# One-hot rows of the expert gate matrix: from VectorE compares to a TensorE difference and two ScalarE functions

## The edit

The compare for b leaves VectorE. A row of -b of each token stays token-major in bf16 (nbTM). For each group of four tokens, one 512-column matmul of nbTM with stretched identity columns puts -b of each pick beside each of the four 128-wide stretches, and a second one, of ones and the row 0..127, adds the column number. ScalarE takes the absolute value into SBUF and then relu(1 - 2|d|), which is one where the numbers agree and zero elsewhere; that is Rb4. This runs one group ahead. The compare for a stays on VectorE, but Lb has two buffers in place of four. GT is moved out of PSUM by ScalarE in even groups and by VectorE in odd ones. The transpose that made bT is gone.

```diff
-        bT = sb("bT", [128, TB], F32)
         gT = sb("gT", [128, TB], F32)
-        Lb = sb("Lb", [128, 4, 128], BF16)
-        Rb = sb("Rb", [128, 4, 128], BF16)
+        Lb = sb("Lb", [128, 2, 128], BF16)
+        Rb4 = sb("Rb4", [128, 2, 4, 128], BF16)
+        nbTM = sb("nbTM", [128, 2, 128], BF16)
+        onesrow = sb("onesrow", [1, 128], BF16)
...
+                S.op('dve', lambda e: e.tensor_scalar(out=nbTM[:, tt, :], in0=breal.rearrange("p h k -> p (h k)"), scalar1=-1.0, scalar2=None, op0=ALU.mult))
...
-                    for (srcv, dstv) in [(areal, aT), (breal, bT), (gate, gT)]:
+                    for (srcv, dstv) in [(areal, aT), (gate, gT)]:
...
         def gbuild(b):
-            psm = None
-            for t in range(TB):
-                ls = t % 4
-                S.op('dve', lambda e: e.tensor_scalar(out=Rb[:, ls, :], in0=iota_b[:], scalar1=bT[:, t:t + 1], scalar2=None, op0=ALU.is_equal))
-                S.op('dve', lambda e: e.tensor_scalar(out=Lb[:, ls, :], in0=iota_b[:], scalar1=aT[:, t:t + 1], scalar2=gT[:, t:t + 1],
-                                                      op0=ALU.is_equal, op1=ALU.mult))
-                if t % 4 == 0:
-                    psm = bankA[t // 4 % 4]
-                mm(psm[:, (t % 4) * 128:(t % 4 + 1) * 128], Rb[:, ls, :], Lb[:, ls, :], True, True, signal=True)
-                if t % 4 == 3:
-                    t0 = t - 3
-                    S.op('act', A(out=GT[:, t0:t0 + 4, :], in_=psm[:, :].rearrange("p (t c) -> p t c", t=4), func=AF.Copy))
+            absd = RA[:, 0:1024].rearrange("p (s n) -> p s n", s=2)
+
+            def d_stage(g):
+                t0 = 4 * g
+                tt, tl = t0 // 128, t0 % 128
+                pd = bankA[g % 2]
+                mm(pd[:, :], nbTM[:, tt, :], identb[:, tl:tl + 4].unsqueeze(2).to_broadcast([128, 4, 128]), True, False)
+                mm(pd[:, :], onesrow[0:1, :], iota_b[0:1, :].unsqueeze(1).to_broadcast([1, 4, 128]), False, True, signal=True)
+                S.op('act', A(out=absd[:, g % 2, :], in_=pd[:, :], func=AF.Abs))
+                S.op('act', A(out=Rb4[:, g % 2].rearrange("p t c -> p (t c)"), in_=absd[:, g % 2, :], func=AF.Relu, scale=-2.0, bias=1.0))
+
+            def g_stage(g):
+                t0 = 4 * g
+                pg = bankA[2 + g % 2]
+                for t in range(4):
+                    tk = t0 + t
+                    ls = tk % 2
+                    S.op('dve', lambda e: e.tensor_scalar(out=Lb[:, ls, :], in0=iota_b[:], scalar1=aT[:, tk:tk + 1], scalar2=gT[:, tk:tk + 1],
+                                                          op0=ALU.is_equal, op1=ALU.mult))
+                    mm(pg[:, t * 128:(t + 1) * 128], Rb4[:, g % 2, t, :], Lb[:, ls, :], True, True, signal=True)
+                src = pg[:, :].rearrange("p (t c) -> p t c", t=4)
+                if g % 2 == 0:
+                    S.op('act', A(out=GT[:, t0:t0 + 4, :], in_=src, func=AF.Copy))
+                else:
+                    S.op('dve', lambda e: e.tensor_copy(out=GT[:, t0:t0 + 4, :], in_=src))
+
+            d_stage(0)
+            for g in range(64):
+                if g + 1 < 64:
+                    d_stage(g + 1)
+                g_stage(g)
```

More of the change, by code:

```diff
@@ L408, in build_nc @@
         S.op('dve', lambda e: e.memset(ap=epst[:], constant=EPS))
+        S.op('dve', lambda e: e.memset(ap=onesrow[:], constant=1.0))
         S.op('act', A(out=cact_f[:], in_=col("c", 0, 8), func=AF.Silu), deps=[e_setup])
```

## The program it belongs to

```python
s1 = jnp.einsum('chk,nk->chn', q[..., :PEER_HALF_DIM], keys_1)
s2 = jnp.einsum('chk,nk->chn', q[..., PEER_HALF_DIM:], keys_2)
v1, i1 = lax.top_k(s1, PEER_TOPK_HALF)
v2, i2 = lax.top_k(s2, PEER_TOPK_HALF)
cand = (v1[..., :, None] + v2[..., None, :]).reshape(PEER_CHUNK, PEER_HEADS, -1)
cand_idx = (i1[..., :, None] * N_KEYS + i2[..., None, :]).reshape(PEER_CHUNK, PEER_HEADS, -1)
top_s, pos = lax.top_k(cand, PEER_TOPK)
experts = jnp.take_along_axis(cand_idx, pos, axis=-1)
gate = jax.nn.softmax(top_s.astype(jnp.float32), axis=-1).astype(hc.dtype)
act = jax.nn.gelu(jnp.einsum('chkd,cd->chk', jnp.take(expert_u, experts, axis=0), hc))
return jnp.einsum('chk,chkd->cd', gate * act, jnp.take(expert_v, experts, axis=0))
```

## Where the time went without the edit

| quantity | value |
|---|---|
| median of 3 runs | 8995.23 us (8938.32 to 9013.1) |
| the profiled execution, its own time | 8829.98 us |
| its span, slowest core | 8828.7 us |
| spans of the 8 cores | 8791.9 to 8828.7 us |
| mean granted TensorE clock of the slowest core | 0.847 |
| PE busy | 6592.2 us (75%) |
| DVE busy | 5550.3 us (63%) |
| ACT busy | 2838.2 us (32%) |
| chain that ended last, by engine | PE 40%, DVE 26%, issue 15%, ACT 9%, DMA 8% |

### Profiler output for the unedited kernel

One profiled execution on the slowest core, in us unless ns is written; L12 is line 12 of the kernel. 1 busy time (PEld: TensorE's weight loads), 2 busy tenths in 40 slices (PEclk: granted clock), 3 DMA queues, 4 the chain that ended last, 5 costly groups with the idle time before them and its releaser, 6 DMA issues.

```text
span 8828.7 us, 164946 instructions; the slowest of 8 cores (8791.9 to 8828.7 us)
## 1 busy us (share of the span) xinstructions
PE 6592.2 (75%) x40296; PEld 3975.9 (45%) x40296; DVE 5550.3 (63%) x21465; ACT 2838.2 (32%) x5225; POOL 48.9 (1%) x96
## 2 busy tenths in 40 slices
PE   4366568787777878778787777878777787877879
PEld 3143235354444535545354454535445353554535
DVE  2833466847666585666838576584766748576683
ACT  1232142342423324242342424234242332424222
POOL 0000000000000000000000000000000000000000
PEclk8578779799797978979798897979979798897979
DMA  9379945355353544535355353535535354453537
GB/s 201 72 174 221 220 139 191 126 191 201 120 196 120 200 149 168 205 119 187 115 202 181 131 204 123 193 134 182 210 115 196 118 203 153 162 208 120 191 118 270
DMA packets 207513, 1484.96 MB, mean 168 GB/s; under 512 B 22512, under 2 KB 22512, under 8 KB 30864
## 3 DMA queue, kind: packets, MB, share of 16 engines
q1 hardware_dynamic: 184320, 1342.26, 42.0%
q0 software_dynamic: 13248, 96.47, 7.1%
q10 hardware_dynamic: 9040, 35.69, 1.1%
HBM read 1470.14 MB, written 100.66 MB: 178 GB/s over the span
## 4 chain that ended last, share of the span: by engine, by line
PE 40%; DVE 26%; issue 15%; ACT 9%; DMA 8%; DVEq 1%; ACTq 0%; SPq 0%; POOL 0%; POOLq 0%
PE bankA L150 29%; DVE RA L150 12%; PE accB L150 11%; DVE Rb L150 6%; ACT L150 5%; DMA ring<-wsrc 4%; DVE Wt L150 4%; ACT RA L150 3%; DVE Lb L150 3%; DMA ring<-wscr 1%; ACT ga L150 1%; DVEq L92 1%; DMA wscr<-ring 1%; DMA ring<-adaw 1%; DVE xbuf L150 1%
## 5 line engine op out<-in xcount | busy, mean ns | idle before, releaser
L150 PE MATMUL bankA<-hTb,ring 128*128 128x256 bf16 x22016 | 2954.0, 284 | 187.7 <-ACT RA L150 103.6
L150 DVE TENSOR_TENSOR Wt<-ga,Rbig 128x256 bf16<-128x256 bf16 x2048 | 1212.0, 592 | 2643.3 <-ACT ga L150 2582.3
L150 PE MATMUL accB<-ring,Wt 128*128 128x512 bf16 x8192 | 2240.4, 398 | 820.2 <-DVE Wt L150 649.0
L150 PEld LDWEIGHTS bankA<-hTb,ring 128*128 128x128 bf16 x22016 | 2208.7, 102 | 923.2 <-issue 297.3
L150 ACT ACTIVATE ga<-bankA 128x256 bf16<-128x256 f32 x2048 | 782.1, 383 | 3597.8 <-PE bankA L150 2658.6
L150 PE MATMUL bankA<-Lb,Rb 128*128 128x128 bf16 x4096 | 1084.9, 265 | 646.1 <-DVE Rb L150 376.1
L150 PEld LDWEIGHTS accB<-ring,Wt 128*128 128x128 bf16 x8192 | 750.8, 100 | 1634.8 <-issue 1130.2
L150 DVE TENSOR_SCALAR Lb<-iota_b,aT,gT 128x128 bf16<-128x128 bf16 x4096 | 1272.1, 311 | 0.0
L150 DVE TENSOR_SCALAR Rb<-iota_b,bT 128x128 bf16<-128x128 bf16 x4096 | 1024.9, 250 | 0.0
L150 PEld LDWEIGHTS bankA<-Lb,Rb 128*128 128x128 bf16 x4096 | 425.9, 104 | 1309.7 <-issue 1308.9
L150 ACT ACTIVATE Rbig<-bankA 128x512 bf16<-128x512 f32 x1024 | 608.1, 597 | 1013.2 <-PE bankA L150 929.1
(11 more groups left out here) (65 smaller groups left out, 2465.2 us busy)
## 6 DMA issues: line engine op xcount, KB each, us to landing
ring<-wscr SPq DMA_DIRECT2D x1200, 1024.0 KB, 5.8
ring<-wsrc POOLq DMA_DIRECT2D x80, 1024.0 KB, 28.7
wscr<-ring SPq DMA_DIRECT2D x80, 1024.0 KB, 16.1
xbuf<-x ACTq DMA_DIRECT2D x16, 1024.0 KB, 4.8
out<-xbuf ACTq DMA_DIRECT2D x16, 1024.0 KB, 4.0
ring<-adaw POOLq DMA_DIRECT2D x12, 1024.0 KB, 30.7
rows_bc<-rows ACTq DMA_DIRECT2D x1, 1536.0 KB, 13.7
smallp_sb<-smallp ACTq DMA_DIRECT2D x1, 416.5 KB, 4.2
```

Source lines behind the costliest of these rows:

```text
L150: ins = getattr(self.engs[eng], name)(*args, **kw)
```

## Expected

The prediction took the Lb round trip through TensorE, with difference matmuls and odd evictions, to bound the gate build: 2.05 us a group against 1.55, 510 us more, 470 after clock; 9,465 us, between 9,180 and 9,680.

## Timing with the edit

Run time went up by 11.0%.

With the change the kernel takes 9855.83 us (median of 10 runs, 9741.36 to 9894.97). The kernel before, measured beside it, takes 8946.8 us (10 runs, 8829.46 to 9026.51). The medians are about 910 us apart. They count every run, while the ratio of 1.1097 (95% interval 1.1022 to 1.1173) leaves out the slow ones, in which one die took over 1% longer than the other at a lower granted clock or the time was over 1.5% above the fastest, so it isn't the quotient of the medians (1.102). The two profiled executions have spans of 9755.2 and 8828.7 us, 926 us apart.

What follows compares the result with a forecast made beforehand.

Steps and rivals of the forecast that it cites:

- VectorE-bound: Gate build before the change: VectorE busy all the time, 1.55 us a group, 1,590 us in 16 blocks, all on the path.
- the removed Rb: Gate build: the Rb write that the change removes takes 0.17 us of VectorE by the starts.
- its new lower bound: Gate build: VectorE alone would need 1.2 us a group on average, evictions included; not expected to be reached.
- that trip: Gate build: Lb write, weight load, matmul and back to VectorE, 0.8 us for two tokens, 1.6 a group.
- two 512-column difference matmuls: Between groups in TensorE's order: 0.43 us each at 1.2 GHz, about 0.3 us a group not hidden.
- 1.5 us of work a group: ScalarE in the gate build: 1.5 us of work a group, so it doesn't bind.
- the term for VectorE's eviction in odd groups: Starts after the last matmul and delays the next Lb: about 0.7 us, partly hidden by the difference matmuls.
- a clock that the added columns might raise: Gate build: a higher clock shortens matmuls and takes some back, so 510 us more becomes 470.
- the 510 us of the prediction's sum: Gate build: 2.05 us a group on average in place of 1.55, over 64 groups and 16 blocks, 510 us more.

## Afterwards

### Why the prediction was right about the direction and wrong about the size

The main cause of the measured 910 us: the change takes work from an engine that was full, but at the same time cuts Lb from four buffers to two and puts new work into the order of TensorE and VectorE. The gate build becomes a chain of round trips from VectorE to TensorE and back, with that new work on the way. A group of four tokens goes from 1.54 to 2.37 us; 0.826 us x 64 groups x 16 blocks is 846 us. With four buffers put back alone, a group takes 1.79 us and the gate builds of a core 1,898 in place of 2,492 us: 594 us, two thirds of the loss, go away. The buffers do this only together with the new work, for two in the kernel before cost 251 us. Of the rest, about 250 us are new work that doesn't fit under the old period even with four buffers: TensorE is then busy for 94% of the stage (65.57 of 70 us), and with its difference matmuls left out as well a group takes 1.59 us. The last 73 us are a late start of each block's gate build.

Step by step:

- The prediction took the stage of the kernel before as VectorE-bound, and as wholly on the path. Right: VectorE was busy for 40.00 of 40 us there, and 919 of the 926 us between the two profiled spans lie in it.
- It put the removed Rb at 0.17 us a token and said that VectorE wouldn't reach its new lower bound, because two Lb buffers make it wait for a matmul. Right: VectorE is idle for 831.4 us before Lb writes.
- It sized that trip, from one Lb write to the one two tokens later, at 0.8 us. Nearly right: 0.83 in the changed kernel. In the kernel before with two buffers it was 0.84 and 0.94, and a group took 1.79 us.
- It let the two 512-column difference matmuls add 0.3 us to each group. Right in the sum, wrong in place: they add 0.58 us to the odd group, and nothing to the even one, for there VectorE's eviction hides them. With them left out after the first two groups of a block, a group took 2.09 in place of 2.37 us.
- It gave ScalarE 1.5 us of work a group and said that it doesn't bind. Right: ScalarE is busy for 44.71 of 70 us, and with all evictions moved to it a group took 2.25 us, less than 2.37.
- The step that failed is the term for VectorE's eviction in odd groups: "about 0.7 us, of which the matmuls of the difference hide a part", put into the sum as 0.3 us net. It is the other way round. The eviction must wait for the last product (1.05 us after the last pair of Lb) and then holds VectorE for 0.61, 0.83 us more than a plain trip, and it is the difference matmuls that vanish behind it. That is 0.53 us missing for two groups, 270 us in all; the trips, 0.03 us too short each, are another 60. Where 1.9 us was forecast for an even and 2.2 for an odd group, 1.66 and 3.07 were measured. With all evictions given back to ScalarE, a group took 2.25 us: the term goes and one pair of difference matmuls comes out from behind it (4.48 us for two groups, from 4.73).
- A cost was missed: at the start of a block, abs of group 0 stands on ScalarE's queue behind a load of tokens that waits for the output store. The first group took 7.5 us in 14 of 16 blocks. Issuing that load after the gate build brought it to 3.4 us, 58 us less in the gate builds of a core. In the kernel before the same load stands at the same place, and the first group took 1.5 us: VectorE made both operands of the first product, and ScalarE's first work was an eviction.
- It took back 40 us for a clock that the added columns might raise. The granted clock is 0.50, 1.2 GHz, in all 16 gate builds, before and after. The lower mean clock of the whole execution, 0.814 against 0.847, is not a cause either: between the gate builds the mean is 0.93 in both, and only the time at 0.50 grew, from 1,573 to 2,492 us.

So the 510 us of the prediction's sum, with 270 for the eviction and 60 for the trips, come to 840, near the 846 us that the groups lost; with the 73 at the starts of blocks that is 913 of the 919 us. The range ended at 9,680 us, and the eviction's 270 us alone, put on the 9,465 forecast, go past it.

The Trainium skill, page "ScalarE: Activation LUTs", section "Rules for kernel authors", advises VectorE rather than ScalarE for relu. The trace doesn't contradict it: abs and relu of four tokens hold ScalarE for 0.60 and 0.63 us, where the four compares that they replace held VectorE for 4 x 0.17 us by their starts. But these are different operations, and no run here puts the relu on VectorE.

### What to carry to other kernels

Before moving work off a full engine, write down what it will wait for once it has time: if it may be only two tiles ahead, the period becomes the whole trip through the other engine and back, plus all that stands in either engine's order on the way. Price such a trip from the end of one operation to the start of its reader, and follow one full period by hand, since whether two costs add or hide each other depends on their order. Look too at what already sits in the queue of the engine that gets new work: a transfer that waits for another transfer cost nothing until something behind it became urgent.

### What the runs showed of the hardware that was not expected

- A 512-column matmul at 1.2 GHz held TensorE for longer than its columns take. In the changed kernel the two starts are 0.57 us apart (9411.32, 9411.89), and the next product follows 0.53 later; 512 / 1.2 GHz is 0.43. The weight load of the second (0.10 us) began at 9411.88, just ahead of it. The Trainium skill, page "TensorE: Matmul & The Clock Gate", section "Wait — 56ns, not 53.3ns?", gives N / 1.2 GHz from start to start at the lower clock, 426.7 ns for 512 columns, back to back. Here each matmul has its own weights, and the trace has 0.53 to 0.57 us, which is what counts; that the weight load is the whole difference wasn't tested.
- With four Lb buffers in the changed kernel TensorE was busy for 65.57 of 70 us and the granted clock still was 0.50, 1.2 GHz, in that window; in the kernel before it is 0.50 with 27.46 of 40 us.
- What it costs here to pass from one engine to the other: from the end of an Lb write to the weight load that waits for it 0.11 to 0.12 us, but 0.22 to 0.23 at the first product of each group in the kernel before, with four buffers and with two; from the end of a matmul to VectorE's next start about 0.1.
